# Mixer's norm: eight squared chunks added in f32 on GpSimd, one product with ones in place of four

## The diff under test

For the mixer's norm (M) alone, GpSimd adds all eight squared chunks: the first pair in place, each later pair into itself and then into the running sum, both in f32, and only the last sum is written as bf16 into `sq`. One product with ones, in slot 9, replaces the four of slots 6 to 9. ScalarE keeps the first pair of squares where it is, so its third and fourth pairs reuse the second pair's place and wait for the addition just before. The feed-forward norm is as it was.

```diff
         for p in mp:
-            if 6 <= j < 10:
-                self.norm_sum(p, "M", j - 6)
+            if j == 9:
+                self.norm_sum(p, "M", 3)
             if 4 <= j < 8:
                 self.norm_sq(p, "M", j - 4)
...
-        if k == 0:
+        first = 3 if kind == "M" else 0
+        if k == first:
...
-        e.matmul(b[:, 0:p.n], lhsT=self.m["ones"][:, :], rhs=self.c.ring["sq"].buf(kind, *p.id, k)[:, 0:p.n], start=k == 0, stop=k == 3).then_inc(*s.pe_norm.inc(kind, *p.id, k))
+        e.matmul(b[:, 0:p.n], lhsT=self.m["ones"][:, :], rhs=self.c.ring["sq"].buf(kind, *p.id, k)[:, 0:p.n], start=k == first, stop=k == 3).then_inc(*s.pe_norm.inc(kind, *p.id, k))
...
         if k >= 2:
-            e.wait_ge(*s.pool_norm.at(kind, *p.id, k - 2))
+            e.wait_ge(*s.pool_norm.at(kind, *p.id, k - 2 if kind == "F" else k - 1))
...
-            i, c = 2 * (k % 2) + z, 2 * k + z
+            i, c = 2 * (k % 2 if kind == "F" else min(k, 1)) + z, 2 * k + z
...
+    def norm_add(self, p, k):
+
+        e, s, n = self.e, self.s, p.n
+        ring = self.c.ring["sq"]
+        hv = p.hnM[:].bitcast(F32)
+        v = [hv[:, 2 * i:2 * i + 2, :].rearrange("p a b -> p (a b)")[:, 0:n] for i in range(4)]
+        a, b = (v[0], v[1]) if k == 0 else (v[2], v[3])
+        e.wait_ge(*s.act_norm.at("sq", "M", *p.id, 2 * k + 1))
+        self.whole()
+        if k == 0:
+            self.add(a, a, b).then_inc(*self.done(s.pool_norm, "M", *p.id, 0))
+            return
+        self.add(a, a, b).then_inc(*self.done(s.pool_norm, "pair", *p.id, k))
+        e.wait_ge(*s.pool_norm.at("pair", *p.id, k))
+        if k == 3 and ring.before("M", *p.id, 3):
+            e.wait_ge(*s.pe_norm.at(*ring.before("M", *p.id, 3)))
+        out = ring.buf("M", *p.id, 3)[:, 0:n] if k == 3 else v[0]
+        self.add(out, v[0], a).then_inc(*self.done(s.pool_norm, "M", *p.id, k))
```

More of the change, by code:

```diff
@@ L511, in norm_sq @@
     def norm_sq(self, p, kind, k):
-        self.c.ring["sq"].add(kind, *p.id, k)
+        if kind == "F" or k == 3:
+            self.c.ring["sq"].add(kind, *p.id, k)
     def up(self, p, j):
@@ L619, in norm_sum @@
         e, s = self.e, self.s
-        if k == 0:
+        first = 3 if kind == "M" else 0
+        if k == first:
             self.bank("m" if kind == "M" else "nf", ("norm", kind) + p.id, s.dve_norm.at(kind, *p.id, 7))
         b = self.m["ps"][self.c.bank[("norm", kind) + p.id]]
-        if p.i == 0 and k == 0:
+        if p.i == 0 and k == first:
             e.wait_ge(*s.dve_mix.at("ones"))
         e.wait_ge(*s.pool_norm.at(kind, *p.id, k))
-        e.matmul(b[:, 0:p.n], lhsT=self.m["ones"][:, :], rhs=self.c.ring["sq"].buf(kind, *p.id, k)[:, 0:p.n], start=k == 0, stop=k == 3).then_inc(*s.pe_norm.inc(kind, *p.id, k))
+        e.matmul(b[:, 0:p.n], lhsT=self.m["ones"][:, :], rhs=self.c.ring["sq"].buf(kind, *p.id, k)[:, 0:p.n], start=k == first, stop=k == 3).then_inc(*s.pe_norm.inc(kind, *p.id, k))
     def proj(self, p, name, block, freed, split=False):
@@ L1469, in norm_sq @@
         e, s, n = self.e, self.s, p.n
+        if kind == "M":
+            return self.norm_add(p, k)
         ring = self.c.ring["sq"]
```

## What the kernel has to compute

```python
def rmsnorm(x, g):
    xf = x.astype(jnp.float32)
    y = xf * lax.rsqrt(jnp.mean(xf * xf, axis=-1, keepdims=True) + NORM_EPS)
    return (y * g.astype(jnp.float32)).astype(x.dtype)

def trunk_layer(x, lp, pos0, past):
    h = rmsnorm(x, lp['g_mix'])
    z = h @ lp['w_in']
    ...
    x = x + jnp.concatenate([o_attn, o_conv, o_gmlp, o_pool], axis=-1) @ lp['w_out']
    up = rmsnorm(x, lp['g_ffn']) @ lp['w_up']
    up, ffn_state = causal_dwconv(up, ffn_past, lp['ffn_conv_w'])
    gate, val = jnp.split(up, 2, axis=-1)
    x = x + (jax.nn.silu(gate) * val) @ lp['w_down']
```

## Where the time went without the edit

| | |
|---|---|
| time, median of 3 | 3159.98 us (3158.09 to 3162.28) |
| profiled execution | 3168.97 us, span 3167.4 us on the slowest core |
| TensorE products | 2875.1 us busy, 91% of the span |
| VectorE | 1875.3 us, 59% |
| ScalarE | 1624.9 us, 51% |
| GpSimd | 1458.3 us, 46% |
| mean granted TensorE clock, slowest core | 0.967 |

### One profiled run, no edit

How to read it: one execution, slowest core, us unless ns; L and a number is a source line. 1 busy time by engine, 2 the same in 40 slices (tenths; PEclk the granted TensorE clock), 3 DMA queues, 4 the chain that set the end, 5 groups by cost and what they waited for, 6 DMA issues and landing times.

```text
span 3167.4 us, 57854 instructions; the slowest of 8 cores (3141.1 to 3167.4 us)
## 1 busy us (share of the span) xinstructions
PE 2875.1 (91%) x15590; PEld 1353.0 (43%) x15590; DVE 1875.3 (59%) x4137; ACT 1624.9 (51%) x3403; POOL 1458.3 (46%) x1649
## 2 busy tenths in 40 slices
PE   4678988889899999999999999999999999999997
PEld 2234434344444444444444444444444444444443
DVE  3358366387384765757574665747466575747562
ACT  1455364275364755545464654536375553636462
POOL 1246354275263644445363544536264443626362
PEclk9789999999999999999999999999999999999998
DMA  7379755597744534354554635444453634444353
GB/s 174 61 174 215 151 177 124 142 204 185 204 151 125 189 119 158 126 155 129 159 161 122 185 128 152 134 140 143 125 178 120 194 133 143 138 135 140 111 171 108
DMA packets 157022, 474.03 MB, mean 150 GB/s; under 512 B 17880, under 2 KB 20390, under 8 KB 156582
## 3 DMA queue, kind: packets, MB, share of 16 engines
q1 hardware_dynamic: 141990, 422.74, 41.9%
q0 software_dynamic: 14720, 47.59, 9.9%
HBM read 452.71 MB, written 65.12 MB: 163 GB/s over the span
## 4 chain that ended last, share of the span: by engine, by line
PE 65%; issue 9%; DVE 8%; ACT 7%; DMA 7%; POOL 3%; SPq 1%; DVEq 0%; ACTq 0%; POOLq 0%
PE psb L801 26%; PE psb L825 15%; PE psb L640 9%; PE psb L782 7%; ACT Pn L843 2%; DMA io<-x_p 2%; POOL sq L1419 1%; PE psb L677 1%; ACT L843 1%; DMA im_d<-wsF 1%; DMA wsM<-wm 1%; DVE cc L1377 1%; ACT cc L843 1%; POOL act L1419 1%; DMA wsF<-wu 1%
## 5 line engine op out<-in xcount | busy, mean ns | idle before, releaser
L801 PE MATMUL psb<-hnF,wsF 128*128 128x512 bf16 x5376 | 1221.4, 383 | 15.9 <-DVE fhalo L1383 6.8
L801 PEld LDWEIGHTS psb<-hnF,wsF 128*128 128x128 bf16 x5376 | 520.1, 98 | 652.5 <-issue 64.8
L843 ACT ACTIVATE cc<-psb,coltS 128x512 f32<-128x512 f32 x704 | 477.9, 689 | 563.5 <-PE psb L801 446.6
L825 PE MATMUL psb<-act,wsF 128*128 128x512 bf16 x2816 | 671.6, 390 | 15.5 <-DMA wsF<-wd 10.1
L1419 POOL TENSOR_TENSOR cc<-cc,ct 128x511 f32<-128x511 f32 x352 | 447.6, 1272 | 214.1 <-DVE fhalo L1383 134.1
L1419 POOL TENSOR_TENSOR act<-cc 128x512 bf16<-128x512 f32 x352 | 464.0, 1320 | 0.1
L825 PEld LDWEIGHTS psb<-act,wsF 128*128 128x128 bf16 x2816 | 274.3, 100 | 349.2 <-issue 54.7
L640 PE MATMUL psb<-hnM,wsM 128*128 128x512 bf16 x1624 | 383.7, 382 | 3.9 <-DVE hnM L1135 2.4
L1373 DVE SCALAR_TENSOR_TENSOR cc<-psb,coltS,cc 128x511 f32<-128x511 f32 x352 | 262.3, 745 | 210.6 <-ACT cc L843 210.5
L1377 DVE SCALAR_TENSOR_TENSOR cc<-psb,coltS,cc 128x510 f32<-128x510 f32 x352 | 261.2, 742 | 55.3 <-ACT ct L843 53.7
L1375 DVE SCALAR_TENSOR_TENSOR cc<-psb,coltS,cc 128x510 f32<-128x510 f32 x352 | 263.3, 748 | 37.7 <-DVE cc L1373 1.4
(11 more groups left out here) (222 smaller groups left out, 3153.8 us busy)
## 6 DMA issues: line engine op xcount, KB each, us to landing
wsF<-im_u SPq DMA_DIRECT2D x308, 512.0 KB, 4.1
wsM<-im_m SPq DMA_DIRECT2D x168, 512.0 KB, 4.1
wsF<-im_d SPq DMA_DIRECT2D x224, 352.0 KB, 3.0
wsF<-wu POOLq DMA_DIRECT2D x44, 512.0 KB, 8.8
im_u<-wsF SPq DMA_DIRECT2D x44, 512.0 KB, 8.3
y_p<-scr SPq DMA_DIRECT2D x64, 256.0 KB, 2.6
io<-x_p SPq DMA_DIRECT2D x56, 256.0 KB, 6.6
wsF<-wd POOLq DMA_DIRECT2D x32, 352.0 KB, 6.9
```

What stands on the lines that cost most here:

```text
L801: ins = e.matmul(b[:, p.sm * h * 256:p.sm * h * 256 + n], lhsT=wt[:, o:o + 128], rhs=p.hnF[:, k, 0:n], start=k == 0, stop=k == 7)
L825: ins = e.matmul(b[:, 0:n], lhsT=wt[:, k * 128:(k + 1) * 128], rhs=p.act[:, half * HK + k, 0:n], start=half == 0 and k == 0, stop=half == ...
L843: return self.e.activation(out=out, in_=in_, func=func, **kw)
```

## Measured

The kernel now needs 2.2% more time.

The changed kernel took 3232.67 us (median of four) against 3159.64 us; the ratio is 1.0219 with a 95% interval of 1.0194 to 1.0245. Executions in which the cores of one die had a lower clock, here one of 3399.76 us, count in a median but in no ratio and no range of times, and without that one the changed kernel took 3222.37 to 3234.23 us. The direction was the forecast one. The loss was 73 us by the medians and 69 by the ratio, where 54 were forecast, and the median lies 5 us above the range.

The account below looks back on a forecast made before the run. GpSimd, not TensorE's own work, was taken to bound slots six to nine of a stage. Fifteen stages times 4.0 us, 60, plus 2 for the first stage, minus 8 absorbed: 3160 + 54 = 3214 us, range 3194 to 3228.

Parts of the forecast that it names:

- The direction: Whole kernel: slower by over 0.2%, chance 0.91; within 0.2% 0.04; faster by over 0.2% 0.05.
- The queue's price: Slots 5 to 7: three more GpSimd additions a stage, 1.3 us each; last addition about 4.0 us later, 60 us in all.
- the last term: Later waits on transfers, 7% of the chain that ended last, may absorb 8 us of the delay, an estimate.
- the normalisation shifts along: Behind the last addition: the normalisation and the next slots shift with the delay of about 4.0 us.
- inside the same delay: ScalarE's third and fourth pairs of squares wait for the preceding addition, holding up evictions, with no delay beyond GpSimd's.
- count little: Slots 6 to 8: 48 products fewer, 11 us of TensorE, of which little counts because TensorE already waits for GpSimd.
- The first stage: The stage without up-projections: the added GpSimd additions cost some 2 us there.

## Review

### Why the prediction was right in its mechanism and short in its size

The main cause is GpSimd's queue. In slots 5 to 9 of the stage looked at GpSimd was already the slower engine, 4.10 us of work a slot against TensorE's 3.62, and the change put three more additions of 1.27 us there; a slot with two norm additions took it 5.50 us. With the additions alone put into the kernel before, it took 1.0180 of its time; with the three additions taken out of the changed kernel and its one product and tighter waits of ScalarE kept, 0.9982. So the additions alone give four fifths of the measured 2.19%, and without them nothing of it is left; the last fifth, 12 us, fits what TensorE's clock cost, below.

- The queue's price, forecast as 4.0 us a stage and 60 us in all, was right: counted from slot 4 of its stage, GpSimd's last norm addition ended 4.2 us later, 63.4 us over the fifteen stages (mean of the cores), and 61.7 with the additions alone.
- The step that failed is the last term, 8 us taken off because later waits on transfers may absorb that much of the delay. On balance nothing came off: behind the last addition the slots up to 13 were 0.6 us shorter, and everything outside them and the start 1.4 us longer. TensorE's waits on transfers fell by 4.2 us, from 81.6 to 77.4 (mean of the cores, summed from the waits of each); the share of transfers in the chain of the whole run (7%) was no evidence that they end a wait behind these slots. Delay was absorbed elsewhere, and more of it, against the forecast that the normalisation shifts along: ScalarE, no longer late with its evictions, started the norm's logarithm 2.48 us behind the last addition instead of 3.54, 16 us in all. With the additions alone the slots behind the last addition were 12.2 us shorter.
- What took that back is a term that the forecast put at nothing without saying so, TensorE's clock. The waits gather in two places of a stage, 2.65 and 3.16 us in the one looked at, instead of three of 0.21 to 0.26 us, and around them the granted clock was 0.50 in 91 of 120 norms, against 3 before. Norms with the half clock behind the last addition took 1.7 us more for the slots up to 13 than those without, 13 us a core; with TensorE's waits filled by idle products, so that its clock stayed up, these slots were 9 us shorter than in the changed kernel. So 9 to 13 us are the clock, by the slots; the whole time, 1.0197 with the waits filled against 1.0219, is too close to confirm it.
- Waits of ScalarE "inside the same delay": right. Given places of their own for all squares, so that ScalarE waited for no addition, the kernel took 3236 and 3241 us, no less than the changed kernel; TensorE's two waits became one of 5.97 us, and the last additions ended as late.
- The products "count little": right. Three fewer products with no additions more were worth 6 us, not 21.
- The first stage was taken as 2 us and was 4.1 us longer up to its first norm.

Where the forecast has 60 + 2 - 8 = 54 us, the profiled execution has 63.4 up to the last additions, 4.1 ahead of the first norm, -0.6 behind the last additions and 1.4 elsewhere, 68.3 us on the mean core. This divides up what was measured and does not test it.

The Trainium skill, "GPSIMD Engine Reference", section "Performance versus the Vector engine", has VectorE about twice as fast at elementwise work; here a 128x512 addition took GpSimd 1.27 us and VectorE 0.69 us (its residual additions, one operand of which lies in a bank), which agrees. Exchanging a product of about 0.22 us for an addition of 1.27 us pays only where the engine that adds has time to spare.

### What to carry to other kernels

Moving work off the busiest engine (TensorE, 91% over the run) onto one with 46% says nothing until the slots that receive it are looked at: there GpSimd, in the stage looked at, stood for some 0.2 us at a time and no longer. Compare the receiving engine's work in one slot with the slot's length, and count what queues up to the next point where another engine waits for it. Look behind that point too for an engine that is late itself and can make up part of the delay. When a wait could not be avoided, several short ones were cheaper for TensorE here than one long one of a like sum: 51 waits for additions, 75 us on one core, went with 11 us of half clock around the norms; one wait a stage, 5.97 us in the one looked at and some 90 us on a core, went with 90.

### What the runs showed of the hardware

In the changed kernel TensorE's clock was at its lower level, 1.2 of 2.4 GHz, behind waits of only two to three microseconds in some stages, and for a while into the work behind them; in one stage, with waits of 2.65 and 3.16 us, it stayed up. In another TensorE waited 2.63 us for a bank up to 1468.11, the granted clock was 0.50 right there, and the slot's sixteen products took 5.14 us instead of 3.61 (stretches with length, busy times of TensorE, its weight loads, VectorE, ScalarE and GpSimd, granted clock, DMA share and GB/s; then timeline):

```profile
1464.00:1467.80 3.80, 1.48 (x7) 0.49 (x5) 2.06 (x3) 3.21 (x6) 3.73 (x3) 1.00 0.62 215
1467.80:1471.20 3.40, 3.09 (x8) 1.17 (x9) 0.28 (x4) 1.88 (x4) 3.09 (x4) 0.50 0.12 49
```

```profile
1468.11 5.14 PE L803 MATMUL psb<-hnF,wsF 128*128 128x512 bf16 x16 [2.63 <-DVE fhalo L1385]
1474.88 0.38 PE L628 MATMUL psb<-sq,ones_bf 128*128 128x512 bf16 x1 [1.63 <-POOL sq L1421]
```

Part of that came back at once: the next wait was 1.63 us here and 3.16 in the stage without the dip, because GpSimd's queue ended when it ended. The sums bear this out: up to the last addition the changed kernel lost 63.4 us with its dips and 61.7 with the waits filled by idle products, behind it -0.6 and -9.7. So it is the dip behind the last wait that costs. The Trainium skill, "TensorE: Matmul & The Clock Gate", section "HAM oscillation — how this bites in real kernels", tells of products that start cold behind each wait for a transfer; the traces agree, also for waits on another engine, with 47 us of half clock around the norms on a core here against 1 before.
